# Encoder layer on eight cores: keys of the first two tiles summed piece by piece as x lands, the last square sum of a tile taken in the next

## The chip, the cores and the metric

The kernel runs on all 8 cores of one Trainium2 chip. Two cores share one sequence of the batch (4 sequences): each computes keys and values for all 4096 positions and the queries, the output and the feed-forward part for its half of them. The metric is device time of the slowest core, in microseconds.

## The reference, cut to what matters

```python
h = rms_norm(x, g_attn_norm[l])
proj = h @ w_in[l]
q_lat, kv_lat, k_rope, fq, fk, fv, f_logit = jnp.split(proj, split_idx, axis=-1)
kv = (rms_norm(kv_lat, g_kv_lat[l]) @ w_ukv[l]).reshape(B, S, MLA_HEADS, QK_NOPE + V_HEAD)
k_pe = apply_rope(k_rope[:, :, None, :], cos, sin)      # cos, sin from positions
# 8 MLA heads: softmax attention over [k_nope, k_pe], in chunks of 64
# 8 FoX heads: softmax attention with a forget-gate bias, keys k_fox from fk
log_f = jax.nn.log_sigmoid(f_logit + b_forget[l]);  c = jnp.cumsum(log_f, -1)
x = x + concat(rms_norm(o_mla, g), rms_norm(o_fox, g)) @ w_out[l]
h2 = rms_norm(x, g_ffn_norm[l])
x = x + (silu(h2 @ w_gate[l]) * (h2 @ w_up[l])) @ w_down[l]
return rms_norm(x, g_final_norm)
```

D is 2048, the sequence 4096, the hidden width 5632. Weights and x are float32 in memory; matmuls run in bfloat16.

## The kernel before, in words

Three stages follow each other on every core: the input stage (to about 720 us), the attention over 16 heads, and the output projection with the feed-forward part. Each has a plan, a list of steps that all engines walk in the same order, each engine taking from a step what is its own. Semaphores join the engines. The change is in the input stage, whose plan is written by `input_schedule`.

The input stage goes over 8 tiles of 512 positions. A tile of x comes transposed, as 16 slices of 128 features x 512 positions, in 8 pieces of 2 slices (512 KB as the profile counts them), issued by ACT into a ring of three buffers. For a piece (step `vec`) DVE writes the two slices times the gain as bfloat16 (TENSOR_SCALAR), and ACT writes their squares. Step `psq` is PE's: two matmuls with a matrix of ones add the squares of a piece into bank 7. In ACT's order the square of piece n waits for `psq` of piece n-2, and piece n+3 is issued once piece n is squared and scaled. At `psq` of piece 7 ACT turns the sum into the tile's reciprocal norm (Ln, Exp; it is called rbc). Step `nat` is four small float32 matmuls on PE and a copy on DVE that bring the reciprocal norm into the other layout, for the value blocks.

The projections are taken of the unnormalised slices, and the eviction multiplies by rbc. So each eviction waits for rbc, while the matmuls need only the slices (and, being long sums in a bank, all 16 of them before the bank can be given up). The steps of a tile are:

- `K`, eight FoX heads: 16 matmuls of 512 columns each, evicted by DVE into one of four buffers, then stored to s_ktf by SP.
- `kl`, the latent and the rotary key: three banks of 16 matmuls. DVE copies two, ACT squares them; DVE multiplies the third by the rotary tables, which are read back from s_rope.
- `kln`: two matmuls sum the latent squares; DVE and ACT make the norm (fac), DVE writes the latent, SP stores it to s_kvn. ACT's squares of the next `kl` wait for that store, and DVE's copies for the latent before.
- `V`, four blocks of 128 positions: 48 matmuls of 344 columns into three banks, evicted by ACT and DVE, stored by SP.

Seven banks go round for all of these; PE waits for the eviction of the use seven before. The rotary tables come from `rope`, four steps: two chains of small DVE operations on 128 x 1024 elements, then the sine and the cosine on ACT with a DVE operation behind each; SP stores the tables to s_rope in 12 DMAs at the fourth, and reads 3 pieces back for each `kl`.

Before the change the order was: all pieces, sums and `nat` of tile 0, keys 0 and 1 of it, the same for tile 1, then keys 2 to 5 of both tiles in turn with one `rope` step in each pair, `kl` of tile 0, keys 6, `kln`, `kl` of tile 1, keys 7, `kln`, and eight value blocks among which the pieces of tile 2 are woven. For tiles 2 to 6, `kl`, eight keys and four value blocks are woven with the pieces, the sums and the `nat` of the next tile. Tile 7 runs `kl` and the value blocks first, then the step `seam`, keys 0 and 1, the step `chain` (the cumulated forget gates), and six keys; the query latents follow.

The weights come over POOL's queue, which casts to bfloat16 on the way: head 0 of w_fk at once, head 1 when piece 7 of x has landed, and, when piece 15 has, heads 2 to 5, w_kl in four parts, heads 6 and 7, w_vf in four parts. SP's queue has the small tables first; positions, invf and the others wait for piece 7. w_ql follows the last value block of tile 7.

Where names occur in several stages the profile shows the line of a helper: L88 is every matmul, L94 every ACT operation, L100 to L112 those of DVE, L121 every DMA.

Of the kernel before, what the change touches and what calls it, by code (L numbers as in the profile page):

```python
# [127 lines left out]
def input_schedule():  # L128

    plan = []  # L130
    uses = [0]
    stores = []
    values = [0]
    lats = [0]

    def take(n):
        uses[0] += n
        return list(range(uses[0] - n, uses[0]))

    def kslot(key):  # L140
        stores.append(key)
        return len(stores) - 1

    def put(kind, **kw):
        plan.append(dict(kind=kind, **kw))

    def prep(t):
        out = []
        for c in range(8):
            out.append(lambda c=c: put("vec", t=t, c=c))  # L150
            if c > 0:
                out.append(lambda c=c: put("psq", t=t, c=c - 1))
        out.append(lambda: put("psq", t=t, c=7))
        out.append(lambda: put("nat", t=t, uses=take(1)))
        return out

    held = {}

    def lat(kind, t):
        d = dict(kind=kind, t=t, uses=take(3 if kind == "kl" else 4), lat=lats[0])  # L160
        lats[0] += 1
        if kind == "kl":
            d["store"] = kslot(("kpe", t))
        held[kind, t] = d
        plan.append(d)

    def latn(kind, t):
        put(kind + "n", t=t, lat=held[kind, t]["lat"], uses=take(1))

    def val(t, blk):  # L170
        put("V", t=t, blk=blk, uses=take(3), v=values[0])
        values[0] += 1

    def key(t, h):
        put("K", t=t, h=h, uses=take(1), store=kslot(("K", h, t)))

    def query(g):
        put("Q", t=2 * g, g=g, uses=take(1))

    def weave(main, side):  # L180
        n, m, j = len(main), len(side), 0
        for i, f in enumerate(main):
            f()
            while j < m and (j + 1) * n <= (i + 1) * m:
                side[j]()
                j += 1

    for f in prep(0):
        f()
    key(0, 0)  # L190
    key(0, 1)
    for f in prep(1):
        f()
    key(1, 0)
    key(1, 1)
    for h in range(2, 6):
        key(0, h)
        put("rope", step=h - 2)
        key(1, h)
    lat("kl", 0)  # L200
    key(0, 6)
    key(1, 6)
    latn("kl", 0)
    lat("kl", 1)
    key(0, 7)
    key(1, 7)
    latn("kl", 1)
    weave([lambda t=t, b=b: val(t, b) for b in range(4) for t in range(2)], prep(2))
    for t in range(2, NT - 1):
        main = [lambda: lat("kl", t), lambda: key(t, 0), lambda: key(t, 1), lambda: latn("kl", t)]  # L210
        main += [lambda h=h: key(t, h) for h in range(2, 8)] + [lambda b=b: val(t, b) for b in range(4)]
        weave(main, prep(t + 1))
    t = NT - 1
    lat("kl", t)
    val(t, 0)
    latn("kl", t)
    for b in range(1, 4):
        val(t, b)
    put("seam")
    key(t, 0)  # L220
    key(t, 1)
    put("chain", uses=take(2))
    for h in range(2, 6):
        key(t, h)
    key(t, 6)
    key(t, 7)
    put("vones")
    for g in range(4):
        lat("ql", 2 * g)
        if g == 1:  # L230
            put("cb", uses=take(1))
        query(3 - g)
        latn("ql", 2 * g)
    return plan, stores
# [265 lines left out]
def build_program():  # L500
# [12 lines left out]
    w_fk = din("w_fk", [8, 128, 16, 128])  # L513
# [56 lines left out]
    with contextlib.ExitStack() as es:  # L570
# [193 lines left out]
        def pe_program(pe):  # L764
# [17 lines left out]
            for d in IN:  # L782
                kind, t = d["kind"], d.get("t")
                if kind == "psq":
                    c = d["c"]
                    if c == 0 and t > 0:
                        pe.wait_ge(*ac_in.at(("rbcln", t - 1)))
                    pe.wait_ge(*ac_in.at(("sq", t, c)))
                    for kk in range(2):
                        m = pe.matmul(banks[7], onesb, sq[:, (t * 8 + c) % 2, kk], c == 0 and kk == 0, c == 7 and kk == 1)  # L790
                    m.then_inc(*pe_in.up(("psq", t, c)))
                elif kind == "nat":
                    n = d["uses"][0]
                    pe.wait_ge(*l_id.at("id"))
                    pe.wait_ge(*ac_in.at(("rbc", t)))
                    b = bank_for(n)
                    for blk in range(4):
                        m = pe.matmul(b[:, blk:blk + 1], rb(t)[:, blk * 128:(blk + 1) * 128], identf[:, 0:1], True, True)
                    m.then_inc(*pe_in.up(("acc", n), ("nat", t)))
                elif kind in ("kl", "ql"):  # L800
                    w = wkl if kind == "kl" else wql
                    for ch, n in enumerate(d["uses"]):
                        b = bank_for(n)
                        for k in range(16):
                            pe.wait_ge(*dv_in.at(("h", t, k)))
                            pe.wait_ge(*(l_wkl[k // 4] if kind == "kl" else l_wql).at("w"))
                            m = pe.matmul(b, w[:, k, ch * 128:(ch + 1) * 128], hb(t)[:, k], k == 0, k == 15)
                        m.then_inc(*pe_in.up(("acc", n)))
                elif kind in ("kln", "qln"):
                    n, nb = d["uses"][0], 2 if kind == "kln" else 4  # L810
                    b = bank_for(n)
                    for i in range(nb):
                        pe.wait_ge(*ac_in.at(("zq", d["lat"], i)))
                        m = pe.matmul(b, onesb, lst2[:, i] if kind == "kln" else sqq[:, i], i == 0, i == nb - 1)
                    m.then_inc(*pe_in.up(("acc", n), ("lsum", d["lat"])))
                elif kind == "V":
                    bs = [bank_for(n) for n in d["uses"]]
                    blk = d["blk"]
                    for k in range(16):
                        pe.wait_ge(*dv_in.at(("h", t, k)))  # L820
                        pe.wait_ge(*l_wvf[k // 4].at("w"))
                        for j in range(3):
                            m = pe.matmul(bs[j][:, 0:344], hb(t)[:, k, blk * 128:(blk + 1) * 128], wvf[:, k, j * 344:(j + 1) * 344], k == 0, k == 15)
                            if k == 15:
                                m.then_inc(*pe_in.up(("acc", d["uses"][j])))
                elif kind in ("K", "Q"):
                    n = d["uses"][0]
                    b = bank_for(n)
                    pe.wait_ge(*(l_wfk[d["h"]].at("w") if kind == "K" else l_wqr[0].at(0)))
                    for k in range(16):  # L830
                        pe.wait_ge(*dv_in.at(("h", t, k)))
                        m = pe.matmul(b, wfk[:, d["h"], k] if kind == "K" else wqr[:, 0, k], hb(t)[:, k], k == 0, k == 15)
                    m.then_inc(*pe_in.up(("acc", n)))
                elif kind == "chain":
                    lflat = lpos.rearrange("p n h -> p (n h)")
                    pe.wait_ge(*l_tri.at("tri"))
                    pe.wait_ge(*ac_in.at("lpos"))
                    for n, w in zip(d["uses"], (trif, onesf)):
                        pe.matmul(bank_for(n)[:, 0:256], w, lflat, True, True).then_inc(*pe_in.up(("acc", n)))
                elif kind == "cb":  # L840
                    n = d["uses"][0]
                    b = bank_for(n)
                    pe.wait_ge(*dv_in.at("rel"))
                    pe.transpose(b[:, 0:128], rel.rearrange("p h a -> p (h a)"), identf).then_inc(*pe_in.up(("acc", n)))
# [617 lines left out]


        def pool_program(po):
            po.dma_start(wfk[:, 0], w_fk[0]).then_inc(*l_wfk[0].landed("w"))
            po.wait_ge(*l_x[7 % 3].at(7))
            po.dma_start(wfk[:, 1], w_fk[1]).then_inc(*l_wfk[1].landed("w"))
            po.wait_ge(*l_x[15 % 3].at(15))
            for h in range(2, 6):
                po.dma_start(wfk[:, h], w_fk[h]).then_inc(*l_wfk[h].landed("w"))  # L1470
            for i in range(4):
                po.dma_start(wkl[:, i * 4:(i + 1) * 4], w_kl[:, i * 4:(i + 1) * 4]).then_inc(*l_wkl[i].landed("w"))
            for h in range(6, 8):
                po.dma_start(wfk[:, h], w_fk[h]).then_inc(*l_wfk[h].landed("w"))
            for i in range(4):
                po.dma_start(wvf[:, i * 4:(i + 1) * 4], w_vf[:, i * 4:(i + 1) * 4]).then_inc(*l_wvf[i].landed("w"))
            po.wait_ge(*pe_in.at(("acc", AFTER_V7)))
# [389 lines left out]
```

## Time and profile before

| what | us |
|---|---|
| median of 3 runs | 3815.16 |
| lowest and highest run | 3789.2, 3948.68 |
| profiled execution, its own time | 3791.98 |
| its span on the slowest core (5) | 3790.4 |
| spans of the 8 cores | 3780.2 to 3790.4 |
| PE busy | 3620.9 |
| DVE, ACT, POOL busy | 1081.4, 1031.1, 188.3 |

The span runs from the first to the last instruction of the slowest core; the execution's own time lies 1.6 us above it. All cores show a granted TensorE clock of 0.985 to 0.987 of full speed on the mean. Busy times are unions over the engine's operations, and PE's include short waits inside a merged stretch.

### The profile page before, as it was taken

How to read it: one execution, taken by the hardware profiler on the slowest of the kernel's cores; microseconds unless marked ns; L12 is line 12 of the kernel's file. 1: busy time of each engine (PE TensorE's matmuls, PEld its weight loads, DVE VectorE, ACT ScalarE, POOL GpSimd, SP SyncE). 2: the span in 40 equal slices, each digit the busy share in tenths (PEclk: the TensorE clock that was granted, in tenths of full speed). 3: DMA queues.
4: the chain of work that ended last, by engine and by line, in shares of the span. 5: the costliest groups of instructions: out<-in, count | busy, mean ns of one | idle time of the engine just before them, and what ended most of it. 6: DMA issues, size and time to landing. Idle time of an engine off the chain costs nothing.

```text
span 3790.4 us, 54720 instructions; the slowest of 8 cores (3780.2 to 3790.4 us)
## 1 busy us (share of the span) xinstructions
PE 3620.9 (96%) x21221; PEld 1859.9 (49%) x21221; DVE 1081.4 (29%) x1887; ACT 1031.1 (27%) x1625; POOL 188.3 (5%) x343
## 2 busy tenths in 40 slices
PE   6899999988887999998999999999999999999999
PEld 2455555555554656663444444444444444444444
DVE  3223322466666444444531010110003011110003
ACT  2122221477774666661220000000001000000001
POOL 0000001000010000000000000001000000001000
PEclk8999999999998999999999999999999999999999
DMA  8533324343333421228424444436358644445543
GB/s 190 128 95 88 105 75 98 98 84 76 93 89 91 94 59 39 46 61 251 157 50 77 78 76 75 78 62 118 60 91 221 138 77 78 75 77 100 94 74 105
DMA packets 181323, 362.23 MB, mean 96 GB/s; under 512 B 72048, under 2 KB 109936, under 8 KB 171152
## 3 DMA queue, kind: packets, MB, share of 16 engines
q0 software_dynamic: 46560, 177.66, 27.1%
q1 hardware_dynamic: 125296, 147.52, 12.8%
q10 hardware_dynamic: 9216, 33.56, 3.1%
q8 instruction: 176, 2.88, 0.3%
q14 instruction: 75, 0.61, 0.1%
HBM read 453.80 MB, written 71.37 MB: 139 GB/s over the span
## 4 chain that ended last, share of the span: by engine, by line
PE 92%; DMA 3%; DVE 2%; issue 1%; ACT 1%; SPq 1%; ACTq 0%; DVEq 0%
PE bank L88 91%; DMA arena<-s_ots 1%; DVE arena L103 1%; PE bank L91 1%; ACT arena L94 1%; DMA arena<-xT 1%; DMA s_rope<-arena 1%; SPq L121 1%; DMA s_vm<-arena 1%; DVE bank L103 0%; DVE arena L100 0%; DVE arena L109 0%; ACT arena L97 0%; DMA arena<-s_rope 0%; DVEq L82 0%
## 5 line engine op out<-in xcount | busy, mean ns | idle before, releaser
L88 PE MATMUL bank<-arena 128*128 128x512 bf16 (+5 forms) x20708 | 3599.5, 335 | 133.6 <-ACT arena L94 53.7
L88 PEld LDWEIGHTS bank<-arena 128*128 128x128 bf16 x20708 | 1830.6, 99 | 1885.9 <-issue 211.3
L94 ACT ACTIVATE arena<-bank 128x1024 bf16<-128x1024 f32 (+1 forms) x496 | 391.5, 790 | 1259.5 <-PE bank L88 1258.1
L94 ACT ACTIVATE arena<-arena 128x512 bf16<-128x512 f32 (+6 forms) x266 | 196.0, 742 | 1081.1 <-DVE arena L103 619.5
L94 ACT ACTIVATE arena<-bank,arena 128x512 bf16<-128x512 f32 (+4 forms) x712 | 383.2, 627 | 327.5 <-PE bank L88 283.2
L103 DVE TENSOR_TENSOR arena<-arena,bank 128x512 bf16<-128x512 f32 x176 | 121.0, 688 | 1078.1 <-PE bank L88 1078.1
L103 DVE TENSOR_TENSOR arena<-bank,arena 128x258 f32<-128x258 f32 (+3 forms) x252 | 143.1, 586 | 703.4 <-PE bank L88 664.3
L103 DVE TENSOR_TENSOR arena<-arena 128x512 f32<-128x512 f32 (+8 forms) x279 | 173.5, 644 | 41.4 <-ACT arena L94 21.0
L109 DVE SCALAR_TENSOR_TENSOR arena<-bank,arena 128x512 f32<-128x512 f32 (+1 forms) x192 | 138.0, 728 | 150.2 <-PE bank L88 126.9
L100 DVE COPY arena<-bank 128x512 bf16<-128x512 bf16 (+4 forms) x187 | 81.1, 455 | 234.6 <-PE bank L88 175.2
L103 DVE TENSOR_TENSOR bank<-bank,arena 128x512 f32<-128x512 f32 (+3 forms) x256 | 116.0, 494 | 90.9 <-PE bank L88 90.2
L109 DVE SCALAR_TENSOR_TENSOR arena<-arena 128x512 bf16<-128x512 f32 (+4 forms) x71 | 102.4, 1474 | 55.5 <-ACT arena L94 45.7
L121 POOL DMA_DIRECT2D arena<-w_gate x88 | 46.6, 529 | 914.6 <-PE bank L88 606.3
L100 DVE CAST arena<-bank 128x512 bf16<-128x512 f32 x96 | 64.1, 685 | 74.6 <-PE bank L88 60.2
L106 DVE TENSOR_SCALAR arena<-bank,arena 128x344 bf16<-128x344 f32 x64 | 25.5, 400 | 181.0 <-PE bank L88 170.1
L121 POOL DMA_DIRECT2D arena<-w_up x88 | 46.7, 531 | 489.4 <-PE bank L88 489.4
L121 POOL DMA_DIRECT2D arena<-w_down x88 | 46.6, 540 | 468.8 <-PE bank L88 452.6
L91 PE MATMUL bank<-arena 128*128 128x128 bf16 (+1 forms) x513 | 42.0, 221 | 27.4 <-DVE arena L100 18.1
L106 DVE TENSOR_SCALAR arena<-arena 128x512 bf16<-128x512 f32 (+1 forms) x135 | 60.2, 488 | 25.1 <-DMA arena<-xT 24.4
L91 PEld LDWEIGHTS bank<-arena 128*128 128x128 bf16 (+1 forms) x513 | 33.2, 98 | 35.7 <-issue 28.9
L112 DVE TENSOR_REDUCE arena<-arena 128x4 f32<-128x512 f32 (+2 forms) x74 | 45.8, 619 | 14.8 <-ACT arena L94 7.8
L106 DVE TENSOR_SCALAR arena<-bank 128x512 bf16<-128x512 f32 x32 | 22.0, 689 | 53.9 <-PE bank L88 53.3
(31 smaller groups left out, 134.4 us busy)
## 6 DMA issues: line engine op xcount, KB each, us to landing
arena<-w_gate POOLq DMA_DIRECT2D x88, 512.0 KB, 6.2
arena<-w_up POOLq DMA_DIRECT2D x88, 512.0 KB, 6.3
arena<-w_down POOLq DMA_DIRECT2D x88, 512.0 KB, 6.3
arena<-xT ACTq DMA_DIRECT2D x64, 512.0 KB, 4.7
arena<-x_own SPq DMA_DIRECT2D x16, 1024.0 KB, 10.3
out<-arena SPq DMA_DIRECT2D x15, 1024.0 KB, 4.0
s_ktf<-arena SPq DMA_DIRECT2D x64, 128.0 KB, 3.9
s_vf<-arena SPq DMA_DIRECT2D x32, 256.0 KB, 2.0
```

The lines of the kernel that those rows point to most:

```text
L88: return self if self.e is None else self.e.matmul(out, lhsT=lhsT, rhs=rhs, start=start, stop=stop)
L91: return self if self.e is None else self.e.transpose(out=out, in_=in_, identity=identity)
L94: return self if self.e is None else self.e.activation(**kw)
L100: return self if self.e is None else self.e.tensor_copy(out=out, in_=in_)
L103: return self if self.e is None else self.e.tensor_tensor(out=out, in0=in0, in1=in1, op=op)
L106: return self if self.e is None else self.e.tensor_scalar(out=out, in0=in0, scalar1=scalar1, scalar2=scalar2, op0=op0, **kw)
L109: return self if self.e is None else self.e.scalar_tensor_tensor(out=out, in0=in0, scalar=scalar, in1=in1, op0=op0, op1=op1)
L112: return self if self.e is None else self.e.tensor_reduce(out=out, in_=in_, axis=AX.X, op=op)
L121: return self if self.e is None else self.e.dma_start(out=out, in_=in_)
```

## The change

The order of steps in the input stage, the way of the first keys, and the order of the weight loads are changed; the results are the same sums.

- Tile 0: keys 0 to 3 get their banks ahead. With each piece PE runs the sum of the piece before and then, for each of the four heads, the two matmuls of that piece's slices (step `Kc`). The evictions follow when rbc is there (`ready`).
- Then key 4, `rope` 0, `nat`, key 5, `rope` 1. Tile 1 goes by pieces in the same way with five heads; keys 6 and 7 of tile 0 with `rope` 2 and 3 stand behind its pieces 1 and 4.
- Keys 5 to 7 of tile 1, `kl` of both tiles, the first value blocks and the `kln` steps are interleaved in a new order.
- For tiles 2 to 7 the last square sum stands behind the tile's own `kl` and `nat` behind its `kln` (in tile 7 behind key 0), no longer at the end of the tile before.
- One key of tile 7 is taken ahead of its value blocks.
- POOL loads heads 0 to 3 in four quarters of 4 slices at once, then heads 4 and 5; heads 6 and 7 wait for piece 7, w_kl and w_vf for piece 11.

```diff
+    def part(t, c, held_keys):
+        put("vec", t=t, c=c)
+        if c > 0:
+            put("psq", t=t, c=c - 1)
+        put("Kc", t=t, c=c, parts=held_keys)
+
+    def ready(t, held_keys):
+        for h, n in held_keys:
+            put("K", t=t, h=h, uses=[n], store=kslot(("K", h, t)), spread=True)
...
     def prep(t, before=None):
         out = []
         for c in range(8):
+            if c == 0 and before is not None:
+                out.append(lambda: put("psq", t=before, c=7))
             out.append(lambda c=c: put("vec", t=t, c=c))
+            if c == 1 and before is not None:
+                out.append(lambda: natural(before))
             if c > 0:
                 out.append(lambda c=c: put("psq", t=t, c=c - 1))
-        out.append(lambda: put("psq", t=t, c=7))
-        out.append(lambda: put("nat", t=t, uses=take(1)))
         return out
...
-    for f in prep(0):
-        f()
-    key(0, 0)
-    key(0, 1)
-    for f in prep(1):
-        f()
-    key(1, 0)
-    key(1, 1)
-    for h in range(2, 6):
-        key(0, h)
-        put("rope", step=h - 2)
-        key(1, h)
+    keys0 = spread_keys(0, range(4))
+    for c in range(8):
+        part(0, c, keys0)
+    put("psq", t=0, c=7)
+    ready(0, keys0)
+    key(0, 4)
+    put("rope", step=0)
+    natural(0)
+    key(0, 5)
+    put("rope", step=1)
+    keys1 = spread_keys(1, range(5))
+    for c in range(8):
+        part(1, c, keys1)
+        if c in (1, 4):
+            key(0, 6 + c // 4)
+            put("rope", step=2 + c // 4)
+    put("psq", t=1, c=7)
+    ready(1, keys1)
+    key(1, 5)
+    natural(1)
+    key(1, 6)
     lat("kl", 0)
-    key(0, 6)
-    key(1, 6)
+    key(1, 7)
     latn("kl", 0)
     lat("kl", 1)
-    key(0, 7)
-    key(1, 7)
+    val(0, 0)
     latn("kl", 1)
-    weave([lambda t=t, b=b: val(t, b) for b in range(4) for t in range(2)], prep(2))
+    val(1, 0)
+    weave([lambda t=t, b=b: val(t, b) for b in range(1, 4) for t in range(2)], prep(2))
...
-        weave(main, prep(t + 1))
+        weave(main, prep(t + 1, t))
     t = NT - 1
     lat("kl", t)
+    put("psq", t=t, c=7)
+    key(t, 0)
+    natural(t)
     val(t, 0)
...
+                elif kind == "Kc":
+                    c = d["c"]
+                    for h, n in d["parts"]:
+                        b = bank_for(n)
...
+                        for k in (2 * c, 2 * c + 1):
+                            pe.wait_ge(*dv_in.at(("h", t, k)))
+                            m = pe.matmul(b, wfk[:, h, k], hb(t)[:, k], k == 0, k == 15)
+                        if c == 7:
+                            m.then_inc(*pe_in.up(("acc", n)))
...
         def pool_program(po):
-            po.dma_start(wfk[:, 0], w_fk[0]).then_inc(*l_wfk[0].landed("w"))
+            for q in range(4):
+                po.dma_start(wfk[:, 0:4, q * 4:(q + 1) * 4], w_fk[0:4][:, :, q * 4:(q + 1) * 4].rearrange("h p k m -> p h k m")).then_inc(*l_wfk[q].landed("w"))
+            for h in range(4, 6):
+                po.dma_start(wfk[:, h], w_fk[h]).then_inc(*l_wfk[h].landed("w"))
             po.wait_ge(*l_x[7 % 3].at(7))
-            po.dma_start(wfk[:, 1], w_fk[1]).then_inc(*l_wfk[1].landed("w"))
-            po.wait_ge(*l_x[15 % 3].at(15))
-            for h in range(2, 6):
+            for h in range(6, 8):
                 po.dma_start(wfk[:, h], w_fk[h]).then_inc(*l_wfk[h].landed("w"))
+            po.wait_ge(*l_x[11 % 3].at(11))
```

## Rows read from the trace of the kernel before

**Rows 1.** The page, parts 1 and 2: PE's busy time, and its busy tenths in 40 slices.
```profile
PE 3620.9 (96%) x21221; PEld 1859.9 (49%) x21221; DVE 1081.4 (29%) x1887; ACT 1031.1 (27%) x1625; POOL 188.3 (5%) x343
PE   6899999988887999998999999999999999999999
```

**Rows 2.** Busy time in stretches: from:to, length, busy us by engine, PE clock, DMA share, GB/s.
```profile
0.00:160.00 160.00, 117.70 (x498) 51.49 (x499) 53.27 (x95) 34.61 (x38) 8.86 (x20) 0.90 0.75 165
...
207.70:577.00 369.30, 359.75 (x1972) 194.28 (x1972) 113.27 (x220) 79.29 (x110) 0.00 (x0) 0.99 0.30 90
```

**Rows 3.** The chain of waits, 0 to 700 us: start, duration, what.
```profile
27.99 11.69 PE bank L88 x40
...
58.58 34.24 PE bank L88 x152
...
99.79 26.20 DMA s_rope<-arena
...
140.77 2.02 DMA s_kvn<-arena
...
144.67 61.30 PE bank L88 x400
...
207.71 71.89 PE bank L88 x390
```

**Rows 4.** Instructions in order, 0 to 62 us: start, us, engine, operation, [idle before <-releaser].
```profile
1.55 0.66 POOL L121 DMA_DIRECT2D arena<-w_fk  x1 [0.84 <-POOLq L501]
...
17.24 1.01 PE L88 MATMUL bank<-arena 128*128 128x512 bf16 x2 [0.67 <-ACT arena L94]
...
60.34 2.21 POOL L121 DMA_DIRECT2D arena<-w_vf  x4
```

**Rows 5.** The same view from 60 to 165 us.
```profile
72.19 0.69 DVE L103 TENSOR_TENSOR arena<-bank,arena 128x512 bf16<-128x512 f32 x1 [2.76 <-PE bank L88]
...
73.72 2.35 DVE L106 TENSOR_SCALAR arena<-arena 128x1024 f32<-128x1024 f32 x3
...
79.90 2.55 DVE L109 SCALAR_TENSOR_TENSOR arena<-arena 128x1024 f32<-128x1024 f32 x2
...
94.08 6.36 SPq L121 DMA_DIRECT2D s_rope<-arena  x12
...
153.31 0.98 ACT L94 ACTIVATE arena<-bank,arena 128x344 bf16<-128x344 f32 x2 [0.91 <-PE bank L88]
...
160.31 0.98 ACT L94 ACTIVATE arena<-bank,arena 128x344 bf16<-128x344 f32 x2 [2.61 <-PE bank L88]
```

**Rows 6.** DMA: q0 in 0-20, q1 in 36-41, q0 in 104-118 us; issues with median landing.
```profile
q0 software_dynamic: 144, 0.52, 15.7%
...
q1 hardware_dynamic: 144, 0.13, 7.6%
...
q0 software_dynamic: 291, 2.14, 92.0%
...
arena<-w_fk POOLq DMA_DIRECT2D x1, 512.0 KB, 12.5
...
arena<-xT ACTq DMA_DIRECT2D x23, 512.0 KB, 5.1
arena<-w_vf POOLq DMA_DIRECT2D x4, 1032.0 KB, 52.4
...
arena<-c_invf SPq DMA_DIRECT2D x1, 0.5 KB, 10.4
```

**Rows 7.** Ends of tiles: PE's waits in 160-620 us, and stretches behind the stops.
```profile
PE bank L88 <- ACT arena L94: 11.3, 6, 1.9
...
210.00:213.00 3.00, 3.00 (x8) 1.03 (x7) 0.00 (x0) 0.00 (x0) 0.00 (x0) 0.50 0.00 0
...
431.00:434.00 3.00, 3.00 (x10) 1.07 (x8) 0.00 (x0) 0.00 (x0) 0.00 (x0) 0.59 0.20 41
579.00:582.00 3.00, 3.00 (x9) 1.10 (x8) 0.00 (x0) 0.00 (x0) 0.00 (x0) 0.54 0.01 4
```

**Rows 8.** POOL's load of the query latent's weights, in order of time.
```profile
618.96 0.53 POOL L121 DMA_DIRECT2D arena<-w_ql  x1 [556.42 <-PE bank L88]
```

More of the change, by code:

```diff
@@ L145, in put, with natural, prep @@
         plan.append(dict(kind=kind, **kw))
-    def prep(t):
+    def natural(t):
+        put("nat", t=t, uses=take(1))
+    def prep(t, before=None):
         out = []
         for c in range(8):
+            if c == 0 and before is not None:
+                out.append(lambda: put("psq", t=before, c=7))
             out.append(lambda c=c: put("vec", t=t, c=c))
+            if c == 1 and before is not None:
+                out.append(lambda: natural(before))
             if c > 0:
                 out.append(lambda c=c: put("psq", t=t, c=c - 1))
-        out.append(lambda: put("psq", t=t, c=7))
-        out.append(lambda: put("nat", t=t, uses=take(1)))
         return out
@@ L175, in key, with spread_keys @@
         put("K", t=t, h=h, uses=take(1), store=kslot(("K", h, t)))
+    def spread_keys(t, heads):
+        return [(h, take(1)[0]) for h in heads]
+    def part(t, c, held_keys):
[6 more added lines that the diff above has]
+            put("K", t=t, h=h, uses=[n], store=kslot(("K", h, t)), spread=True)
     def query(g):
@@ L219, in input_schedule @@
     put("seam")
-    key(t, 0)
     key(t, 1)
+    key(t, 2)
     put("chain", uses=take(2))
-    for h in range(2, 6):
+    for h in range(3, 8):
         key(t, h)
-    key(t, 6)
-    key(t, 7)
     put("vones")
@@ L825, in pe_program @@
                                 m.then_inc(*pe_in.up(("acc", d["uses"][j])))
+                elif kind == "Kc":
+                    c = d["c"]
+                    for h, n in d["parts"]:
+                        b = bank_for(n)
+                        if h < 4:
+                            pe.wait_ge(*l_wfk[c // 2].at("w"))
+                        else:
+                            pe.wait_ge(*l_wfk[h].at("w"))
+                        for k in (2 * c, 2 * c + 1):
[3 more added lines that the diff above has]
+                            m.then_inc(*pe_in.up(("acc", n)))
                 elif kind in ("K", "Q"):
+                    if d.get("spread"):
+                        continue
                     n = d["uses"][0]
                     b = bank_for(n)
-                    pe.wait_ge(*(l_wfk[d["h"]].at("w") if kind == "K" else l_wqr[0].at(0)))
+                    if kind == "Q":
+                        pe.wait_ge(*l_wqr[0].at(0))
+                    elif d["h"] < 4:
+                        for q in range(4):
+                            pe.wait_ge(*l_wfk[q].at("w"))
+                    else:
+                        pe.wait_ge(*l_wfk[d["h"]].at("w"))
                     for k in range(16):
@@ L1464, in pool_program @@
         def pool_program(po):
-            po.dma_start(wfk[:, 0], w_fk[0]).then_inc(*l_wfk[0].landed("w"))
+            for q in range(4):
+                po.dma_start(wfk[:, 0:4, q * 4:(q + 1) * 4], w_fk[0:4][:, :, q * 4:(q + 1) * 4].rearrange("h p k m -> p h k m")).then_inc(*l_wfk[q].landed("w"))
+            for h in range(4, 6):
+                po.dma_start(wfk[:, h], w_fk[h]).then_inc(*l_wfk[h].landed("w"))
             po.wait_ge(*l_x[7 % 3].at(7))
-            po.dma_start(wfk[:, 1], w_fk[1]).then_inc(*l_wfk[1].landed("w"))
-            po.wait_ge(*l_x[15 % 3].at(15))
-            for h in range(2, 6):
+            for h in range(6, 8):
                 po.dma_start(wfk[:, h], w_fk[h]).then_inc(*l_wfk[h].landed("w"))
+            po.wait_ge(*l_x[11 % 3].at(11))
             for i in range(4):
                 po.dma_start(wkl[:, i * 4:(i + 1) * 4], w_kl[:, i * 4:(i + 1) * 4]).then_inc(*l_wkl[i].landed("w"))
-            for h in range(6, 8):
-                po.dma_start(wfk[:, h], w_fk[h]).then_inc(*l_wfk[h].landed("w"))
             for i in range(4):
```

## The prediction, made before the change was run

> **What bounds the kernel now.** The page first: TensorE is busy for 96% of the span, and its slices that are not full lie at the start [rows 1]. The table by stage says how much is there: in the first 160 us PE is marked busy for 117.7 us, at a mean clock of 0.90 and partly with work that only waits between two matmuls; from 207.7 to 577 us it lacks 9.6 us [rows 2]. Behind 720 us the change touches nothing, so only the input stage can move. The chain of waits names the losses [rows 3]: one stretch of work (11.69 us, two keys) from 27.99, then PE has almost nothing until 58.58; at 99.79 the stores of the rotary tables take 26.20 us to land, and PE has no free bank from about 124 to 131; at 140.77 the latent store adds 2.02 us; value blocks run without a break only from 144.67, and the latent product of tile 2 follows at 207.71. The engines' lines of the start [rows 4] show why: matmuls come two at a time (1.01 us, so 0.5 us each: the lower clock, 1.2 GHz), each pair behind a square of a piece of x, and w_vf is asked for only at 60.34. At the end of every tile the same chain (last square, Ln, Exp) leaves PE idle for up to 1.9 us, six times, 11.3 us in all [rows 7].
>
> **Prices.** At the upper clock a key is evicted every 0.69 + 2.76 = 3.45 us: a key is 3.45 us, a matmul of 512 columns 0.216; value blocks end 7.0 us apart [rows 5]. What PE must do ahead of the first value block is 16 keys, 55.2, six latent products, 20.7, and 32 matmuls of square sums, 6.9: 83 us, the same before and after. Before, 144.7 us had passed by then, so 61 us are to be won there, not more.
>
> **Tile 0, keys by pieces.** With each piece go eight matmuls and two of the square sum: 10 x 0.216 = 2.2 us, 4.3 at the lower clock. Added are four loads, each a quarter of four heads, with rows of 1 KB on the arena's side where there were 4 KB. Nothing shows such a load with its cast. Bounds: a packet of w_fk costs 0.157 x 16 x 20 us / 144 = 0.35 us, a 1 KB packet of s_ktf 0.076 x 16 x 5 / 144 = 0.042 us [rows 6]; 512 rows over 16 DMA engines make 1.3 to 11.2 us a quarter. I take 3.3, near the 2.8 us (128 x 0.35 / 16) of one head, which has the same bytes. The first quarter lands as head 0 did, 1.55 + 12.5 = 14 us [rows 4, 6]. From there PE works at each piece, and the ring of three buffers is coupled to it: the square of piece n waits for the sum of n-2, now behind key parts, and only then is piece n+3 asked for. At 5.1 us a piece [rows 6] the last one lands at 31 to 34 and the four keys end at about 36, when before the first one ended. POOL's early loads, four quarters and two heads, need 13 + 5.6 us of the DMA engines beside eight pieces, and fit. Keys 4 and 5 fill PE to 44.
>
> **Between tiles 0 and 1** a new wait arises. On DVE, ahead of the first scaling of tile 1, stand six evictions (4.1 us) and the rotary steps 0 and 1, 2.35 us of them and 2.55 us of them [rows 5], with the smaller ones 9 us together; step 0 needs invf, which SP asks for behind piece 7 and which takes 10.4 us to land [rows 6]: 33.5 + 10.4 = 44. So tile 1 starts at 53, PE idles for 9 us and starts again at the lower clock. Pieces 8 to 10 wait in their buffers; piece 11, for which w_kl and w_vf wait, is asked for at 54 and lands at 59: they are issued from 60 to 64, as before, but without six heads ahead of them.
>
> **Tile 1.** Ten matmuls and two sums are 2.6 us a piece, 20.7 us; keys 6 and 7 of tile 0 another 6.9; behind each of these DVE holds the next scaling back (eviction 0.69, rotary step 2 or 3, 1.2 or 2 us), 3 and 3.7 us of PE; the lower clock at the start costs 2.5: 53 + 36.8 = 90 us. Late next is x: its pieces 13 to 15 share the DMA engines with w_kl and w_vf.
>
> **To the first value block.** Three keys and six latent products, 31 us: 121. What covers each load: w_vf's had landed by about 113 in the middle (60.34 + 52.4) and 120 at the end [rows 4, 6]; 16 us of head loads are gone from ahead of them, six more pieces and earlier stores come beside them: 112 to 118, needed from 121 to 126. The rotary stores start at 82 instead of 94.08 [rows 5], 6.4 us of issuing and 26 of landing make 114, the reload 118; DVE stands on it from 107, but the next banks of PE are free and it loses nothing. The latent of tile 0 is then finished at 127, stored at 129, and tile 1's sum can be taken at 130: 2 us of PE behind the first value block. Eight blocks (56), their sums (3) and that wait: the latent product of tile 2 starts at 182 instead of 207.71, and without the lower clock behind it (3 us at 0.50 [rows 7], 1.5 us). **Gain: 27 us.**
>
> **Ends of tiles.** The last sum moves behind the latent product, and the reciprocal's matmuls behind its normalisation: Ln and Exp end about 12.5 us after that product starts, and the first key is evicted at 14.3. Five more stops of 1.9 us go, and the spells at the lower clock behind them: 3 us at 0.59 and at 0.54 with their neighbours cost some 1.5 us each, and three of the five stops have one [rows 7]: **9.5 + 4.5 = 14 us.** A new risk: the last two slices of x are scaled behind the evictions of the last value block, ready 2.4 us after it, used 0.43 + 14 x 0.216 = 3.45 us after it: covered by 1 us.
>
> **Seam.** One key less (3.45 us) covers the load of wql, asked for at 618.96 [rows 8]. Seven keys, 24 us, remain. It has the bytes of four heads, four times 2.8 us, 11 us. I cost it at nothing; without that cover, 3 us.
>
> **Sum.** The profiled execution took 3791.98; less 41 it is 3751. The runs lie at 3789 to 3949 with a median of 3815.16, 23 us above it; for such scatter I add 3: **3754 us**. About 2%, 76 us, is what a measurement of this kernel can tell from no change; all 61 + 14 us would just reach that.
>
> **Rivals.** A is the forecast, 0.60.
>
> B: x starves beside w_vf, 0.18. A packet of w_vf costs 0.92 x 16 x 14 / 291 = 0.71 us [rows 6]; where each x packet of tile 1 stands behind one, a piece takes 8 x (0.71 + 0.17) + 2 = 9 us instead of 5.1. The last three in line cost 12 us: 3763. Against: w_kl comes first. The Trainium skill ("DMA: Bandwidth & Descriptors", Queues, rings and completion order) says that each DMA engine takes turns between its queues packet by packet, which is this rival's mechanism; the 26.20 us of the rotary stores beside w_vf [rows 3] agree.
>
> C: the start goes better, 0.08: the DVE stops hide, value blocks from 110: 3740.
>
> D: the ends of tiles give nothing, 0.08: the last scaling is late, and PE stands at the 15th slice of each latent product. 3751 + 14 = 3765. The margin of 1 us speaks against.
>
> E: slower than before, 0.04. A quarter costs its upper bound, and the ring adds two pieces in line to each: four times (11.2 + 9) are 80 us for tile 0 instead of 34, with everything behind it later: +46 - 41, so 3797. It decides from 19 us for a pair of pieces with its quarter. Against: where the bytes are equal, the price should be near.
>
> Others 0.02.
>
> **Numbers.** Faster by over 2% takes C and more: 0.06. Slower by over 2%: 0.02. The range, 3728 to 3790, goes from below C to above B and D with the scatter of the runs; it leaves out E.
>
> **What would show it.** Right: matmuls of keys between 14 and 36 us; a hole in PE from about 44 to 53 with DVE on 1024-element operations; w_vf landed before 120; the latent product of tile 2 at 175 to 190; PE's 11.3 us on ACT gone, and 2 us less from one latent product to the next. Wrong: key parts that begin well behind 14 us, quarters more than 5 us apart, w_kl issued behind 70 us, or a wait on DVE in each latent product.

## The result and the profile after

The changed kernel takes 3783.86 us (median of 19 runs, lowest 3779.99), the kernel before 3815.16 (19 runs, lowest 3788.15). The ratio is 0.9969, 95% interval [0.9954, 0.9984]: 12 us less, where 41 were forecast. Both kernels have runs that are some per cent longer and scatter up to 4353 us; the ratios compare undisturbed runs, so they, and not the medians, are read here.

The gain is clear of noise and a quarter to a third of the forecast. Two landmarks of the trace tell where it went. Both are read on core 1 of each kernel: the end of the first value block (its first eviction on ACT), which closes the start, and the small transposition in the query stage (PE, L91), which closes the tiles.

| core 1, us | before | after | moved |
|---|---|---|---|
| first value block evicted | 151.6 | 163.6 | +12.0 |
| from there to the transposition | 525.4 | 506.3 | -19.0 |
| transposition | 676.9 | 669.9 | -7.0 |

So the ends of the tiles gave 19 us and the start, forecast at 24 us gained, cost 12. Core 1 is one of eight. On the mean over all eight the first value block comes 9.9 us later, the stretch from there is 19.0 us shorter, the transposition comes 9.1 us earlier and the span is 10.2 us shorter. Nearly all of the gain is thus made in the input stage, and a single core tells it to about 3 us.

Busy time of the kernel after in stretches, core 1 (columns as in [rows 2], whose line for 207.7 to 577 us answers to this one):

```profile
207.70:577.00 369.30, 369.30 (x2061) 202.21 (x2060) 116.99 (x230) 84.40 (x117) 0.00 (x0) 1.00 0.31 95
```

PE is busy for the whole 369.30 us, at a clock of 1.00; before it had 359.75 and 0.99. The 11.3 us on ACT of [rows 7] are gone, with nothing in their place. That is the good half. The other half is in the instructions of the kernel after, core 1, in order of time (columns as in [rows 4]):

```profile
15.09 5.96 PE L88 MATMUL bank<-arena 128*128 128x512 bf16 x20 [15.09 <-DMA arena<-w_fk]
...
37.48 0.88 DVE L106 TENSOR_SCALAR arena<-arena 128x512 bf16<-128x512 f32 x2 [2.83 <-DMA arena<-xT]
...
54.00 0.69 DVE L103 TENSOR_TENSOR arena<-bank,arena 128x512 bf16<-128x512 f32 x1 [9.22 <-DMA s_ktf<-arena]
...
64.69 11.07 PE L88 MATMUL bank<-arena 128*128 128x512 bf16 x40 [16.37 <-DVE arena L106]
...
69.21 2.13 POOL L121 DMA_DIRECT2D arena<-w_kl  x4 [30.19 <-DMA arena<-xT]
...
82.22 0.34 ACTq L121 DMA_DIRECT2D arena<-xT  x1
...
93.24 0.88 DVE L106 TENSOR_SCALAR arena<-arena 128x512 bf16<-128x512 f32 x2 [1.38 <-DMA arena<-xT]
...
103.14 0.88 DVE L106 TENSOR_SCALAR arena<-arena 128x512 bf16<-128x512 f32 x2 [9.01 <-DMA arena<-xT]
...
111.97 0.88 DVE L106 TENSOR_SCALAR arena<-arena 128x512 bf16<-128x512 f32 x2 [7.95 <-DMA arena<-xT]
...
112.60 4.96 PE L88 MATMUL bank<-arena 128*128 128x512 bf16 x12 [4.57 <-DVE arena L106]
```

Two holes are to be seen. In the first, DVE stands for 9.22 us ahead of the eviction of key 4: the ring of four store buffers is full, and the first key's store has not landed. Everything behind it on DVE waits too, the rotary steps and the first scaling of tile 1, so PE idles 16.37 us. While DVE then works through the rotary steps, little is left to load (the last two figures of each line are the mean share of the DMA engines and GB/s):

```profile
50.00:60.00 10.00, 0.00 (x0) 0.00 (x0) 5.47 (x9) 0.00 (x0) 0.00 (x0) 0.61 0.43 118
60.00:70.00 10.00, 5.30 (x15) 1.93 (x16) 5.42 (x8) 3.67 (x4) 0.79 (x2) 0.53 0.32 87
```

In the second hole, pieces 13 to 15 of x (the last asked for at 82.22) land 9.9 and 8.8 us apart, each worth 2.5 us of PE at the upper clock. The DMA queues in two stretches, 74 to 84 and 84 to 112 us, show beside what (queue: packets, MB, share of 16 engines):

```profile
q0 software_dynamic: 476, 1.52, 102.0%
q10 hardware_dynamic: 16, 0.07, 3.1%
...
q0 software_dynamic: 451, 3.27, 73.6%
q10 hardware_dynamic: 451, 1.65, 20.9%
```

q0 carries w_kl and w_vf, q10 x. Until 78.33 nothing of x is in line; asked for then, its first packets run only behind 82 us. From 84 us on x gets exactly one packet for one of q0's. A piece is 128 packets, and 451 in 28 us make 8 us a piece. (The Trainium skill, "DMA: Bandwidth & Descriptors", Queues, rings and completion order, has each engine take turns between its queues packet by packet. The pair of 451 agrees.)

### The profile page after: what moved, and what is told of

It is laid out like the page before. It is cut to its first block, busy times and chain, and to the rows that moved or that the text cites. A ratio compares the mean times of both kernels' runs of the same rounds, so it can differ in the third digit from the quotient of the medians.

```text
span 3779.6 us, 54710 instructions; the slowest of 8 cores (3769.6 to 3779.6 us)
## 1 busy us (share of the span) xinstructions
PE 3607.8 (95%) x21221; PEld 1858.6 (49%) x21221; DVE 1080.4 (29%) x1887; ACT 1030.8 (27%) x1625; POOL 189.2 (5%) x343
## 4 chain that ended last, share of the span: by engine, by line
PE 92%; DMA 3%; DVE 2%; issue 1%; SPq 1%; ACT 0%; DVEq 0%; POOL 0%; ACTq 0%; POOLq 0%
PE bank L88 92%; DMA arena<-xT 1%; DMA arena<-s_ots 1%; PE bank L91 1%; DVE arena L103 1%; SPq L121 1%; DMA s_vm<-arena 1%; DVE bank L103 1%; DMA arena<-w_fk 1%; DVE arena L100 1%; DVE arena L109 1%; DMA s_ktf<-arena 0%; ACT arena L94 0%; DVE arena L106 0%; ACT arena L97 0%
## 5 line engine op out<-in xcount | busy, mean ns | idle before, releaser
L91 PE MATMUL bank<-arena 128*128 128x128 bf16 (+1 forms) x513 | 42.0, 221 | 27.1 <-DVE arena L100 17.5
L91 PEld LDWEIGHTS bank<-arena 128*128 128x128 bf16 (+1 forms) x513 | 33.2, 98 | 35.3 <-issue 28.6
```

The costliest lines, as they stand in the source:

```text
L91: return self if self.e is None else self.e.transpose(out=out, in_=in_, identity=identity)
```

## Experiments

The theory after the result: the ends gave everything; the start loses to DVE's order and to x beside w_kl and w_vf. In the expectations below, theory 1 is the part of it that the run tests. Rivals: both parts gave a little; or the loads are the bound, whatever the order. The table has the landmarks on core 1 and, since one core can be some 3 us off, the mean transposition of cores 0 to 3. All are in us.

| kernel | ratio, 95% interval | first value block | transposition | the same, cores 0 to 3 |
|---|---|---|---|---|
| before | 1 | 151.6 | 676.9 | 678.1 |
| after | 0.9969 [0.9954, 0.9984] | 163.6 | 669.9 | 669.9 |
| ends_only | 0.9964 [0.9928, 1.0000] | 152.3 | 657.8 | 657.0 |
| ends_again | 0.9947 [0.9929, 0.9965] | 153.6 | 659.5 | 657.2 |
| start_only | 1.0017 [0.9988, 1.0047] | 164.0 | 688.1 | 689.5 |
| vf_behind_15 | 0.9983 [0.9960, 1.0005] | 172.0 | 678.3 | 677.2 |
| stores_by_act | 0.9970 [0.9956, 0.9984] | 164.1 | 670.4 | 667.9 |
| three_first_15 | 0.9956 [0.9917, 0.9995] | 161.8 | 668.1 | 667.6 |
| tables_at_start | 0.9978 [0.9967, 0.9989] | 166.3 | 672.6 | 673.1 |
| rope_in_0 | 0.9951 [0.9933, 0.9970] | 153.7 | 660.0 | 659.3 |
| rope_in_0_15 | none | 144.4 | 650.7 | 652.9 |
| rope_in_0_15_three | none | 144.4 | 652.0 | 652.0 |
| best_again | 0.9927 [0.9912, 0.9943] | 145.7 | 652.4 | 652.4 |
| kl11_vf15 | 0.9914 [0.9897, 0.9932] | 140.5 | 646.9 | 647.8 |
| rope_sooner | 0.9957 [0.9940, 0.9973] | 153.4 | 659.2 | 662.0 |
| x_first | 0.9941 [0.9919, 0.9962] | 151.5 | 657.4 | 657.1 |
| x_first_two | 0.9942 [0.9924, 0.9960] | 151.2 | 657.1 | 657.0 |

**The two parts alone.** `ends_only` is the kernel before with the new ends of tiles:

```diff
+    put("psq", t=0, c=7); natural(0)      # behind tile 0's pieces, the same for tile 1
...
-        weave(main, prep(t + 1))
+        weave(main, prep(t + 1, t))       # and tile 7 as in the change
```

> The kernel before with the ends of the tiles alone changed (last square sum behind the latent product, reciprocal's matmuls behind its normalisation, one key of tile 7 ahead of its value blocks). Theory 1 (the ends gave all, the start gave nothing or lost): 14 us less than before, ratio 0.9963, PE's 11.3 us on ACT gone. Theory 2 (both gave a part): 5 to 8 us less, ratio about 0.998.

> ends_only once more, for a narrower interval. The trace of core 1 had the query stage's transposition 19 us earlier than before, that of core 5 the same 19: ratio 0.9950 (0.9940 to 0.9960). If the ends gave only the forecast 14 us: 0.9963.

The transposition comes 19.1 us earlier than before, 17.4 in the second run (21 on the mean of four cores in both), and the first value block is where it was. The second timing's 0.9947 is what was expected of it. Its interval leaves out the rival's 0.998 and just holds the 0.9963 of the forecast 14 us. PE's waits on ACT between 160 and 640 us are gone, as in the kernel after.

`start_only` keeps the new start and the old ends:

```diff
-        weave(main, prep(t + 1, t))
+        weave(main, prep(t + 1))          # psq 7 and nat at the end of prep, as before the change
```

> The changed kernel with the old ends of tiles (sum and reciprocal at the end of the tile before). Theory 1: the start is no gain: 2 to 6 us more than before, ratio 1.001, the latent product of tile 2 begins at about 210 us or later. Theory 2: 4 to 7 us less than before, ratio about 0.9985.

The transposition is 11.2 us later than before (11.4 on four cores), and the first value block 12.4. The whole time, 1.0017, is not told from no change, but its interval leaves out the rival's 0.9985. By the traces of core 1 the two parts are -19 and +11, by four cores -21 and +11; the kernel after has -7 and -8. The parts add up to within 1 or 2 us, and theory 1 holds.

**The wait for w_kl and w_vf.**

```diff
-            po.wait_ge(*l_x[11 % 3].at(11))
+            po.wait_ge(*l_x[15 % 3].at(15))
```

> The changed kernel with one number changed: w_kl and w_vf wait for piece 15 of x (as before the change), not for piece 11. Theory 1 (x of tile 1 starves beside these loads, 8 us a piece): the last pieces land by about 90 instead of 112, tile 1's parts end at 95 instead of 118, the value blocks start about 20 us earlier, with w_vf landed at about 125: 18 to 24 us less than the changed kernel, ratio to before 0.991 to 0.993. Rival (DVE's order, evictions and rotary steps set the pace of tile 1): at most 5 us less than the changed kernel, because the pieces wait for DVE all the same. Third (w_vf is now the bound): value blocks wait for w_vf, and the gain is 5 to 12 us.

x is cured and the kernel is not: the last block of parts starts at 94.28 instead of 112.60, but the transposition comes 8 us later than in the kernel after (7 on four cores). DVE and PE of this kernel in order of time:

```profile
107.03 2.48 DVE L103 TENSOR_TENSOR arena<-bank,arena 128x512 bf16<-128x512 f32 x4 [10.92 <-ACT arena L94]
140.49 0.69 DVE L103 TENSOR_TENSOR arena<-bank,arena 128x512 bf16<-128x512 f32 x1 [30.98 <-DMA s_ktf<-arena]
...
141.33 43.97 PE L88 MATMUL bank<-arena 128*128 128x512 bf16 x235 [20.45 <-DVE arena L103]
```

Four keys of tile 1 are evicted; the fifth waits 30.98 us for a store to leave the ring, and PE runs out of banks for 20.45 us. None of the three expectations had this. In SP's queue the 12 rotary stores (92.25 to 99.3) stand ahead of the key stores (107.80), and both move beside w_vf. The next run puts the rotary stores into ACT's queue:

```diff
 # sp_program, rope step 3:
-                        for q in range(4):
-                            sp.dma_start(ROPE[(0, 2, 1)[ri]]...)
 # act_program, behind the Sign:
+                            for q in range(4):
+                                ac.dma_start(ROPE[(0, 2, 1)[ri]]...)
```

> vf_behind_15 with the 12 rotary stores issued by ACT, so that the stores of keys no longer stand behind them in SP's queue. Theory 1 (SP's queue is first in, first out, and the rotary stores crawl in it beside w_vf, 22 us, and hold back the key stores, the ring of four and PE's banks): PE's 20 us wait at 121 to 141 us shrinks to under 6, 12 to 18 us less than vf_behind_15, ratio 0.994 to 0.995. Rival (the DMA engines are simply full from 89 to 125 us, whichever queue a store is in): the wait stays above 14 us and the ratio near 0.998.

PE's time on DVE evictions falls from 24.2 to 7.2 us, so the queue's order caused most of it. It did not cause all: DVE's eviction of the fifth key still waits 13.96 us for a store, and the next two 7.45 and 6.62, beside w_vf. Only 8 us reach the transposition (9 on four cores), under the forecast 12. PE now waits on ACT for 6.7 us: 2.0 for a square of x, late because ACT issues those stores for 13 us, and 4.6 for a square of the latent, whose copy on DVE stands behind these store waits.

**DVE's order.** On top of vf_behind_15:

```diff
     put("psq", t=0, c=7)
+    for c in range(3):
+        put("vec", t=1, c=c)
     ready(0, keys0)
...
-        part(1, c, keys1)
+        part(1, c, keys1, c > 2)      # without the three pieces' own step
```

> As the run before, and the first three pieces of tile 1 are squared and scaled ahead of tile 0's evictions and rotary steps, so that pieces 11 to 13 are asked for at about 42 to 50 us. If the order on DVE costs what the trace shows (PE idle for 16 us from 48 to 64, then 2 to 4 us at two places), half of that comes back: 6 to 12 us less than vf_behind_15, ratio to before 0.988 to 0.990. Rival (something else, the loads or the lower clock, refills the hole): within 3 us of vf_behind_15.

The transposition comes 10.2 us earlier (9.6 on four cores), within the expected 6 to 12, though the ratio to before, 0.9956, misses the expected 0.988 to 0.990. The hole ahead of tile 1, 15.2 us in vf_behind_15, shrinks to waits of 6.1 and 3.0 us. PE's 20 us behind the key stores stay. The order on DVE is worth what the trace showed.

**The key store.** SP's eight small tables stand ahead of the first key store; here they are loaded at the start, in the kernel after:

```diff
-            sp.wait_ge(*l_x[7 % 3].at(7))
```

> The changed kernel with SP's small tables (positions, invf and six others) loaded at the start, not behind piece 7. Theory 1 (the first key store stands behind seven microseconds of SP's issues and then in a full queue, and DVE's eviction of key 4 waits 9.2 us for its ring slot): that wait falls to 2 to 4 us, tile 1 starts at 58 to 60 us instead of 64.7, 4 to 7 us less than the changed kernel, ratio 0.995 to 0.996. Rival (rotary steps alone hold tile 1 back): tile 1 starts at 63 or later, within 2 us of the changed kernel.

A miss. DVE still waits 7.61 us for the store, tile 1 starts at 69.64 and not at 59, and the transposition comes 2.7 us later (3.2 on four cores). The tables' loads crowd tile 0: PE waits for the first quarter of heads until 20.1 instead of 15.09, and the last piece of x is scaled at 43.55 instead of 37.48. The store, issued at 49.63 with no table ahead of it, takes 9.15 us where it took 9.49; the share of the DMA engines is 0.99 to 1.03 from 50 to 56 us. So this run's theory falls, and SP's issues are not the price; its rival, within 2 us of the changed kernel, was no better.

**The rotary steps out of the way.** With the same loads at the start, the steps go between tile 0's pieces, where DVE waits for x:

```diff
     for c in range(8):
         part(0, c, keys0)
+        if 1 <= c < 5:
+            put("rope", step=c - 1)
```

> The changed kernel with the four rotary steps moved between tile 0's first pieces (DVE is idle there), and SP's small tables loaded at the start. If tile 1's start (PE idle 16 us behind DVE) is owed to the rotary steps and to the first key's store behind SP's small tables: tile 1 starts 10 to 14 us earlier (50 to 54 us), piece 11 and with it w_kl and w_vf too; the last pieces of x still crawl beside w_vf, so a part is lost again: 8 to 14 us less than the changed kernel, ratio 0.993 to 0.995. Rival (the loads of x and heads are the pace): within 3 us of the changed kernel.

> The same, and w_kl and w_vf wait for piece 15. The rotary stores are then long done before w_vf, and x is undisturbed: tile 1 ends at about 80, keys' stores run freely. Then w_vf, landed at about 115, is next: value blocks from about 115, 30 us less than the changed kernel, ratio 0.988 to 0.990. Rival (w_vf now ends the wait, because it is asked for later than it could be): as rope_in_0 or worse.

> The same, and the first three pieces of tile 1 squared and scaled ahead of tile 0's evictions. If the pieces' request times still set the pace: 3 to 8 us less than rope_in_0_15. If the loads are the bound now: within 2 us of it.

> rope_in_0_15_three once more. By its trace the transposition comes 6 to 7 us ahead of ends_only on the four cores read: ratio 0.9930 (0.992 to 0.994), 5 to 8 us below ends_again. If the start by pieces gives nothing: equal to ends_again.

The transposition moves by 9.9 us, within the expected 8 to 14, and a further 9.3 with w_kl and w_vf behind piece 15 (10.6 and 6.4 on four cores). Tile 1 starts at 59.88, not at the expected 50 to 54: the store wait is still 5.59 us. The edit that cost 8 us in vf_behind_15 now gains: the rotary stores, issued from 29 us on, no longer stand ahead of the key stores beside w_vf. Forecast for the two together were 30 us; 19 came (17 on four cores). rope_in_0_15 and rope_in_0_15_three have no ratio and stand with their traces alone. The order of the first three pieces on DVE, worth 10 us before, is now worth nothing (1.2 us later on core 1, 0.9 earlier on four). best_again is rope_in_0_15_three run once more, and has 0.9927 with 0.9947 for ends_again beside it: 7 us, as expected of it. A start by pieces with these edits thus beats the old start. How much of the 7 us the pieces give is not shown, as no kernel has these edits of the rotary steps and tables with the old way of the keys.

**w_kl and w_vf apart.**

```diff
+            po.wait_ge(*l_x[11 % 3].at(11))
             for i in range(4):
                 po.dma_start(wkl[:, i * 4:(i + 1) * 4], ...)
-            po.wait_ge(*l_x[15 % 3].at(15))      # was ahead of w_kl
+            po.wait_ge(*l_x[15 % 3].at(15))      # now ahead of w_vf
```

> rope_in_0_15_three with w_kl alone released by piece 11 again, w_vf by piece 15. Theory: w_kl is 8 us of the DMA engines and its packets are a third of w_vf's, so x loses 2 to 4 us beside it, while the same 8 us are gone from ahead of w_vf and the key stores: 1 to 5 us less than best_again. Rival: any large load beside the last pieces costs their latency three times, and it is 3 to 8 us more than best_again.

5.5 us less on the transposition than best_again (4.6 on four cores), 0.9914 against 0.9927, with intervals that overlap. w_kl beside x does no harm here; what made both together cost must then be w_vf. This is the best of the kernels: its core spans are 3745.9 to 3755.7 us, and by the two ratios it takes about 20 us less than the changed kernel. POOL and PE of its slowest core, 3, in order of time:

```profile
60.85 2.13 POOL L121 DMA_DIRECT2D arena<-w_kl  x4 [15.11 <-DMA arena<-xT]
...
82.56 8.11 PE L88 MATMUL bank<-arena 128*128 128x512 bf16 x36 [0.91 <-DVE arena L106]
83.41 2.30 POOL L121 DMA_DIRECT2D arena<-w_vf  x4 [20.43 <-DMA arena<-xT]
...
93.18 12.96 PE L88 MATMUL bank<-arena 128*128 128x512 bf16 x56 [2.51 <-DVE arena L103]
109.49 12.21 PE L88 MATMUL bank<-arena 128*128 128x512 bf16 x48 [3.35 <-DVE arena L103]
```

Tile 1's last three parts run as one block of 8.11 us behind 82.56; in the kernel after, on core 1, they were three blocks up to 117.6. Stops of PE of about 1 to 3.5 us are left, and at the start the 19.20 us until the first heads have landed.

**The old start, improved.** Three kernels ask what the old start loses, and whether it does as well.

```diff
 # rope_sooner (from ends_only): steps 0 to 3 behind tile 1's pieces, no longer between keys 2 to 5
+    put("rope", step=0); put("rope", step=1)
     key(1, 0)
+    put("rope", step=2)
     key(1, 1)
+    put("rope", step=3)
 # x_first: and keys 0 and 1 of tile 0 behind both tiles' pieces
 # x_first_two: and these two heads by pieces in both tiles, whole heads loaded
```

> ends_only (the old start) with the four rotary steps directly behind tile 1's pieces, about 20 us sooner than they stood. If the old start lost its time to the rotary tables alone (7.1 us for banks at 124 to 131, 3.7 us at 140, and two spells at the lower clock): the tables are there before the first latent product needs them and 10 to 14 us are gained over ends_only, ratio 0.992 to 0.993. Rival (w_vf, landed at about 120, or the key stores take the wait's place): under 4 us over ends_only.

> rope_sooner with both tiles' pieces straight through ahead of every key: no summing by pieces, and x never waits for an eviction. The last piece of tile 1 lands at about 42 instead of 54, and w_vf with all heads is asked for at 42 instead of 55, so PE's 14 to 16 keys and the latents shift: 3 to 8 us less than rope_sooner, ratio 0.990 to 0.992. Rival (keys 0 and 1 of tile 0 had filled time that is now idle): within 2 us of rope_sooner, either way.

> x_first with two heads, not four or five, summed by pieces in both tiles; their weights are whole heads (4 KB rows), the rest as x_first. If summing by pieces is worth its PE time once neither DVE nor the loads stand against it: four keys, 13.8 us, leave the busy part, of which w_vf lets 5 to 12 us through: ratio 0.987 to 0.989. Rival (the load of the second head and PE's order behind it slow x as in the changed kernel): no better than x_first.

rope_sooner is the rival's case: PE's wait for a bank moves from 124 to 107 us and lasts 10.16 us, now again on a key eviction, behind a store for which DVE waits 32.58 us. Nothing is gained over ends_only; on four cores the transposition is 5 us later. x_first has 6 us over rope_sooner in the ratio, with intervals that overlap, 1.8 on core 1 and 4.9 on four cores, within the expected 3 to 8; its ratio of 0.990 to 0.992 was missed. x_first_two adds nothing, though four keys have left the crowded stretch. In all three the DMA share on core 1 from 60 to 120 us is 1.03 or 1.04, and before the change it was 1.03. That the full stretch is why work taken from PE ahead of it bought nothing fits these numbers; no run takes loads out of the stretch to test it.

## Why the prediction was wrong

**Right.** That only the input stage moves. That the 11.3 us on ACT vanish and that the margin of 1 us at the new last scaling holds: PE has no wait at all between 160 and 640 us. The size of the ends was 14 us and 3 more for the first of them, which the text counted in the start; measured 19, with ends_only and ends_again 17 to 21. The first quarter of heads lands at 15.09 (14 forecast). A quarter's price: from 16 to 30 us,

```profile
q0 software_dynamic: 1295, 1.47, 69.1%
q10 hardware_dynamic: 457, 1.66, 40.1%
```

0.691 x 16 x 14 / 1295 = 0.12 us a packet, over 16 engines 3.8 us for 512 of them, against 3.3.

**"Between tiles 0 and 1": 53 us, measured 64.7.** The 9 us hole was foreseen with its place and its engine. The step counted six evictions at 0.69 us on DVE and took no account of what an eviction waits for: the fifth needs the first one's store, and that took 9.49 us in the chain of waits, where the median store took 2.4 between 36 and 46 us before. The term left out is that wait of 9.2 us; the rest is tile 0's last piece at 37.5 instead of 31 to 34.

**"Tile 1": 37 us, measured 53.** The step had w_kl and w_vf issued at 60 to 64 and pieces 13 to 15 asked for at once; they were issued at 69.21 and the pieces asked for at 78 to 82. Late next is x, it said, and the sum then took nothing for it. Rival B had the mechanism and the price of a piece (9 us forecast, 8 to 10 measured) but 12 us and a chance of 0.18. rope_in_0 and rope_in_0_15, which differ in that one wait alone, show that it matters: 9.3 us on core 1, 6.4 on four.

**"To the first value block": 31 us, measured about 39** (the block ends at 163.6 and takes 7). Of the 8 us more, 3.8 are PE's wait for the first evictions of tile 1, behind the norm with ACT's table load, for which the sum has no term. Most of the rest is the clock, 0.91 on the mean from 120 to 160 us, which is worth 3.6 us.

These three terms are 12 + 16 + 8 = 36 us, which is the distance between the first value block's start at 121 and at 157. The first two came from one omission: the sum followed PE and DVE step by step and took each DMA at the latency it had had beside fewer others. Where the first key store was in line, from 42 to 52 us, the DMA share in the kernel after was 0.98 to 1.11, and where the last pieces were, from 74 us on, about 1.0. The trace of before had such stretches too: a share of 1.03 from 60 to 120 us, and q0 alone had 92.0% from 104 to 118 [rows 6]. Between its two full stretches the changed kernel left the DMA engines almost idle (0.43 and 0.32 from 50 to 70 us), because x and the big weights were not asked for before DVE was through; then they came all at once.

**The number.** 3754 us was forecast for a median; the measured 3783.86 is in the range, but the gain of 41 us is three and a half times the measured one. The times given for the rivals lack the 3 us that the sum adds for scatter. Nothing in the runs speaks for rivals C, D or E. Of the signs, the hole in PE came, from 48 to 65 us and not from 44 to 53, and w_kl was issued at 69.21, just short of the 70 that was named as a sign of being wrong.

## What to carry to other kernels

Ask of each wait that is to go what is queued behind the engine that then comes next, and of an eviction what its output buffer waits for. Moving matmuls ahead lost 12 us here. What won it back was the order around them: the rotary steps out of DVE's way, x ahead of the largest weights, and small stores ahead of a long one in the same queue. An edit of one wait had opposite signs (+8 and -9 us on core 1, +7 and -6 on four) depending on what else stood in SP's queue, so such waits should be tried again after each change around them. And read more than one core: two traces of the same kernel differed by up to 4 us on single cores, and by 0.2 and 0.4 on the mean of four.

## What the runs showed of the hardware

x's packets ran one for one of q0's large ones (451 and 451 from 84 to 112 us). While q0's were of 1 KB it was 211 for 256 from 16 to 20 us and 232 for 307 from 24 to 30. Over the whole stretch the counts are 457 and 1295, because from 20 to 24 us q0 had 732 and x 14, though a piece was asked for at 20.18. The same delay is seen at 78.33: the first packets of x run between 82 and 83 us. On empty engines, for the piece asked for at 65.03, they ran within 1 us. So beside a busy q0 a load of x stood for 3 to 5 us before its first packet; no run tells why.

A key store of 128 KB took a median of 2.4 us on little used engines (before, 36 to 46 us; its packets are in [rows 6]) and 9.5 beside the loads of two heads and of x. The ring of four such stores made DVE wait 30.98 us behind rotary stores in the same queue. With those stores in another queue that wait was 13.96 us, still beside w_vf.
